# Final norm of the second token half ahead of the last product: weights on ScalarE, factor on VectorE for two tiles at once

## The chip, the cores and the metric

The kernel runs on one core of a Trainium2 chip. TensorE (PE in the rows) multiplies matrices, VectorE (DVE), ScalarE (ACT) and GpSimd (POOL) work on tiles, and SyncE (SP) issues most transfers. The engines run by themselves and wait for each other on semaphores. The metric is the device time of one execution in microseconds (us), as the median of several runs; lower is better.

## The reference, cut to what matters

Two groups of tokens, 512 of a prompt and 64 of a sample, go through two layers of a transformer trunk. Each layer ends in a gated product with a residual sum, and after the last layer one norm ends the trunk:

```python
def rmsnorm(x, g):
    xf = x.astype(jnp.float32)
    y = xf * lax.rsqrt(jnp.mean(xf * xf, axis=-1, keepdims=True) + EPS)
    return (y * g.astype(jnp.float32)).astype(x.dtype)
...
    gate, up = jnp.split(rmsnorm(x, g_ffn) @ w_gate_up, 2, axis=-1)
    return x + (jax.nn.silu(gate) * up) @ w_down
...
    y_prompt = rmsnorm(xp, g_final)
    y_sample = rmsnorm(xs, g_final)
```

A row has 1024 features (D_MODEL). The change touches only the last norm, the one with `g_final`.

## The kernel before

The residual stream `x` stays in on-chip memory for the whole run, turned so that features are on the 128 partitions: 8 tiles (KT) of 128 features, each with 576 tokens (TOK = 64 + 512). A token half is 288 columns (HALF): half 0 is columns 0 to 287, half 1 the rest. Every engine has one queue of instructions in the order in which the code of its block is written, and no engine takes an instruction past one that waits.

**The last stage.** The down product of a layer runs in three chunks. In a chunk there are 4 pairs of output tiles (m = 0 to 3), and each pair is computed by 7 products of half the size on each side (a Strassen-like scheme, r = 0 to 6), so a chunk has 28 products, counted here as p = 7m + r from 0 to 27. In the last chunk of the last layer a product is 12 matmuls of 288 columns (`down`, L985 to L1015): 4 pieces of the sum, each in three passes of split numbers. For each product ScalarE makes the high part of the weights (`d_high`, L1274: for some r a copy into PSUM, `acc`, ahead of it), VectorE the low part (`d_low`, L1621), both three products ahead, and after the product VectorE adds the result into `x` (`d_add`, L1631), which counts the semaphore `x_added`. VectorE's loop (L1647) takes d_add(p) and then d_low(p+3). TensorE begins a product when its low part is there (`dlo_made`) and when earlier sums have been read out of the bank it adds to (L992 to L1001): product r = 6 waits for d_add of r = 4, product r = 4 for d_add of r = 2.

**The squares for the final norm.** When both halves of a tile of `x` are complete, ScalarE squares it (`split_new` calls `split_x`, L1294 and L1072): tiles 0 to 5 whole, after the weights of products 9, 12, 16, 19, 23 and 26 (d_high runs three ahead, so these are the loop's steps p = 6, 9, 13, 16, 20, 23). GpSimd adds the squares into `sumsq`. Tiles 6 and 7 are complete only with the last pair's products, and are squared by halves in `last_squares` (L1298): tile 6 half 0 (after d_add 24), tile 7 half 1 (after 25), tile 6 half 1 (after 26), tile 7 half 0 (after 27, the last product).

**The norm itself.** TensorE sums the squares over partitions with a matmul against a constant 1/1024 matrix (`mean_of`, L980): for half 1 `sumsq`, then tile 7 and tile 6; for half 0 `sumsq`, then tile 6 and tile 7. Only the first of these six (half 1, `sumsq`) stands ahead of product 27; the other five stand behind it (L1028 to L1034). ScalarE then takes Ln and Exp of each half's mean to get the factor `rstd` (L1335 to L1340, half 1 first), VectorE multiplies `x` by the weight `gain` and the factor, one tile and half at a time (L1667 to L1672, 8 instructions for half 1, 8 for half 0), and SyncE stores two tiles of a half at once (L573 to L576, 8 stores of 288 KB).

Of the kernel before, what the change touches and what calls it, by code (L numbers as in the profile page):

```python
# [32 lines left out]
ACT = mybir.ActivationFunctionType  # L33
AX = mybir.AxisListType.X

P = 128
# [4 lines left out]
DEPTH = 2  # L41
# [9 lines left out]
TOK = DEC + SEQ  # L51
HALF = TOK // 2
KT = D_MODEL // P
# [45 lines left out]
def build(nc, x_t, mem_t, w_mkv, w_in, w_f, w_out, w_gu, w_dn, gains, b_f, ck, cv, clf, cmk, cmv,  # L99
# [8 lines left out]
    x = sb("x", [P, KT, TOK])  # L108
# [6 lines left out]
    gain = sb("gain", [P, 7 * KT])  # L115
    mk = sb("mk", [P, DEPTH, MEM_PAIRS, N_MEM])
    mv = sb("mv", [P, DEPTH, MEM_PAIRS, MB * P])
    rstd = sb("rstd", [P, TOK])
    sumsq = sb("sumsq", [P, TOK])
    work_a = sb("work_a", [P, 2, TOK])  # L120
    work_b = sb("work_b", [P, 2, TOK])
    work_c = sb("work_c", [P, 2, TOK])
# [73 lines left out]
    sem = lambda name: ctx.enter_context(nc.semaphore(name))  # L196
# [12 lines left out]
    score_ready = sem("score_ready")  # L209
# [47 lines left out]
    tail_new = sem("tail_new")  # L257
    tail_hi = sem("tail_hi")
    tail_lo = sem("tail_lo")
    y_made = sem("y_made")  # L260
    y_stored = sem("y_stored")
    cum_dram = nc.dram_tensor("cum_dram", (HEADS, PAST + TOK), F32).ap()
# [445 lines left out]
    def _(pe):  # L708
# [232 lines left out]
        for layer in range(DEPTH):  # L941
            s0, t0 = layer_slab(layer), layer_tile(layer)

            product(s0, t0, 0, 0, xg_hi, xg_lo,
                    before=lambda k: pe.wait_ge(xlo_made, KT * 2 * layer + k + 1))
            if layer == 0:
                turn_mem(MKV_SLABS - 1)
            norm_sum(2 * layer, LAYER_USE[layer])
            if layer == 0:

                pe.wait_ge(wf_lo_made, 1)
                pe.wait_ge(score_free, LAYER_USE[layer] + 2)
                for h in range(2):
                    for k in range(KT):
                        parts = ((wf_hi, xg_hi), (wf_hi, xg_lo), (wf_lo, xg_hi))
                        for n, (w, a) in enumerate(parts):
                            mm = pe.matmul(score[0:HEADS, h, 0:HALF], w[:, k * HEADS:(k + 1) * HEADS],
                                           a[:, k, h * HALF:(h + 1) * HALF],
                                           start=(k == 0 and n == 0), stop=(k == KT - 1 and n == 2))
                    mm.then_inc(score_ready, 1)  # L960
            product(s0 + 1, t0 + 1, 1, 1, xg_hi, xg_lo)
            pe.wait_ge(zeroed, (5, 14)[layer])
            pe.wait_ge(masks_made, 1)
            calls(pe, layer, attention)


            so, to = s0 + IN_TILES, t0 + IN_TILES
            with pe.Fori(1, OUT_TILES // 2) as i:
                for j in range(2):
                    product(i * 2 + (so + j), i * 2 + (to + j), j, j, o_hi, o_lo)  # L970


            sg, tg = so + OUT_TILES, to + OUT_TILES
            product(sg, tg, 0, 0, xg_hi, xg_lo,
                    before=lambda k: pe.wait_ge(xlo_made, KT * (2 * layer + 1) + k + 1))
            norm_sum(2 * layer + 1, attn_use(layer, ATTNS))
            for j in range(1, 4):
                product(sg + j, tg + j, j % 2, j % 2, xg_hi, xg_lo)

            def mean_of(h, squares, first, last):  # L980
                bank = turned if h else score[:, 0, :]
                return pe.matmul(bank[:, 0:HALF], mean, squares[:, h * HALF:(h + 1) * HALF], start=first, stop=last,
                                 skip_group_check=True)

            def down(chunk, m):  # L985

                pair, kts = d_pair(layer, chunk, m), CHUNKS[chunk] // 2
                for r in range(PRODUCTS):
                    n = pair * PRODUCTS + r
                    bank, f = d_bank(pair, r), F_OF[r]  # L990
                    pe.wait_ge(dlo_made, n + 1)
                    if r == 0:  # L992
                        at_least(pe, x_added, (pair - 1) * PRODUCTS)
                    elif r == 1:
                        at_least(pe, x_added, (pair - 1) * PRODUCTS + 6)
                    elif r == 2:
                        pe.wait_ge(x_added, pair * PRODUCTS + 1)
                    elif r == 4:
                        pe.wait_ge(x_added, pair * PRODUCTS + 3)
                    elif r == 6:  # L1000
                        pe.wait_ge(x_added, pair * PRODUCTS + 5)  # L1001
                        if pair == DEPTH * len(CHUNKS) * OUT_PAIRS - 1:

                            pe.wait_ge(sq_added, (KT - 1) * 2 * DEPTH + KT - 3)
                            mean_of(1, sumsq[:, :], True, False)
                    for k in range(kts):
                        if m == 0 and r == 0:
                            pe.wait_ge(flo_made, layer * FT + CHUNK0[chunk] + 2 * k + 1)
                        if m == 0 and r > 1 and k == kts - 1:
                            pe.wait_ge(tail_lo, tail(layer, chunk) + r - 1)  # L1010
                        hi, lo = (w[:, n % RING, k * P:(k + 1) * P] for w in (d_hi, d_lo))
                        for q, (w, a) in enumerate(((hi, f_hi), (hi, f_lo), (lo, f_hi))):
                            mm = pe.matmul(bank, w, a[:, f, k, :], start=(k == 0 and q == 0 and r in (0, 1, 3)),  # L1013
                                           stop=(k == kts - 1 and q == 2), skip_group_check=True)
                    mm.then_inc(d_done, 1)  # L1015

            for chunk, count in enumerate(CHUNKS):
                first, last = max(1, CHUNK0[chunk] // 2), (CHUNK0[chunk] + count) // 2
                with pe.Fori(first, last) as i:
                    for j in range(4):  # L1020
                        product(i * 4 + (sg + j), i * 4 + (tg + j), j % 2, j % 2, xg_hi, xg_lo)
                if chunk == 0:
                    pe.wait_ge(score_free, attn_use(layer, ATTNS) + 2)
                    pe.wait_ge(turned_free, 2 * DEPTH + (layer + 1) * LAYER_ROUNDS)
                for m in range(OUT_PAIRS):
                    down(chunk, m)

        pe.wait_ge(sq_made, KT * 2 * DEPTH + KT + 1)  # L1028
        mean_of(1, work_c[:, 0, :], False, False)
        mean_of(1, work_c[:, 1, :], False, True).then_inc(score_ready, 1)  # L1030
        mean_of(0, sumsq[:, :], True, False)
        mean_of(0, work_c[:, 0, :], False, False)
        pe.wait_ge(sq_made, KT * 2 * DEPTH + KT + 2)
        mean_of(0, work_c[:, 1, :], False, True).then_inc(score_ready, 1)  # L1034

# [2 lines left out]
    def _(act):  # L1038
# [20 lines left out]
        def split_x(norm, m, g):  # L1059

            if norm % 2:
                act.wait_ge(x_new, KT * (norm // 2) + m + 1)
            elif norm:
                last = d_pair(norm // 2 - 1, len(CHUNKS) - 1, m // 2)
                act.wait_ge(x_added, last * PRODUCTS + 6 + m % 2)
            if g is not None:
                act.activation(xg_hi[:, m, :], x[:, m, :], ACT.Copy,
                               scale=gain[:, g * KT + m:g * KT + m + 1]).then_inc(xhi_made, 1)
            if m > 2:
                act.wait_ge(sq_added, (KT - 1) * norm + m - 2)  # L1070
            square = sumsq[:, :] if m == 0 else work_c[:, m % 2, :]
            act.activation(square, x[:, m, :], ACT.Square).then_inc(sq_made, 1)  # L1072
# [147 lines left out]
        for layer in range(DEPTH):  # L1220
# [53 lines left out]
            def d_high(chunk, p):  # L1274
# [14 lines left out]
                if copy is not None:  # L1289
                    act.activation(copy[:, 0:cols], d_weight(pair, r)[:, 0:cols], ACT.Copy)  # L1290
                act.activation(d_hi[:, n % RING, 0:cols], d_weight(pair, r)[:, 0:cols], ACT.Copy) \  # L1291
                    .then_inc(dhi_made, 1)

            def split_new(m):  # L1294

                split_x(2 * layer + 2, m, 1 if layer == 0 else None)

            def last_squares(blocks):  # L1298

                base = (DEPTH * len(CHUNKS) * OUT_PAIRS - 1) * PRODUCTS  # L1300
                for m, h, added in blocks:
                    cols = slice(h * HALF, (h + 1) * HALF)
                    act.wait_ge(x_added, base + added)
                    act.wait_ge(sq_added, (KT - 1) * 2 * DEPTH + m - 2)
                    act.activation(work_c[:, m % 2, cols], x[:, m, cols], ACT.Square).then_inc(sq_made, 1)

            act.wait_ge(kv_stored, 32 * PAIRS * (layer + 1))
            for chunk, count in enumerate(CHUNKS):
# [35 lines left out]
    def _(dve):  # L1344
# [321 lines left out]
                        x_low(2 * layer + 2, n, 1)  # L1666
        for i, cols in enumerate((slice(HALF, TOK), slice(0, HALF))):  # L1667
            dve.wait_ge(rstd_made, 2 * DEPTH + 2 + i)
            for k in range(KT):
                dve.scalar_tensor_tensor(out=x[:, k, cols], in0=x[:, k, cols],  # L1670
                                         scalar=gain[:, 6 * KT + k:6 * KT + k + 1], in1=rstd[:, cols],
                                         op0=ALU.mult, op1=ALU.mult).then_inc(y_made, 1)  # L1672

    ctx.close()

# [105 lines left out]
```

## Time and profile before

| what | value |
|---|---|
| median of 3 runs | 1452.5 us (1452.03 to 1453.01) |
| the profiled execution: its time | 1452.33 us |
| its span, first to last instruction | 1450.5 us |
| mean granted TensorE clock | 0.996 of full speed |
| busy: PE, DVE, ACT, POOL | 1406.3, 856.0, 681.5, 525.6 us |
| the last VectorE line (L1670): 16 instructions | 7.0 us, at the very end |

The span leaves out 1.8 us of the execution's own time, ahead of its first and behind its last instruction. A busy time says how long an engine worked at all, not whether anything waited for it; what the end of the run waited for is read from the order of the last instructions.

### The profile page before, as it was taken

The numbers are of one execution on the slowest core, as the hardware profiler recorded it, in microseconds if no ns is written. First come the engines' busy times: TensorE is split into PE (matmuls) and PEld (weight loads), VectorE is DVE, ScalarE is ACT, GpSimd is POOL, SyncE is SP. The second block draws the span as 40 slices with busy tenths as digits, with TensorE's granted clock in tenths as the row PEclk, the third lists the DMA queues.
The fourth block names the chain that finished last, engine by engine and source line by source line (L and its number), as shares of the span: only waits on it lengthen the run. The fifth ranks groups of instructions, "written<-read, shape, count | busy, mean of one in ns | idle before, by whom it ended". The sixth has DMA issues, their size and how long they took to land.

```text
span 1450.5 us, 25922 instructions
## 1 busy us (share of the span) xinstructions
PE 1406.3 (97%) x10252; PEld 1324.3 (91%) x10252; DVE 856.0 (59%) x1392; ACT 681.5 (47%) x1289; POOL 525.6 (36%) x292
## 2 busy tenths in 40 slices
PE   6899999999999999999999999989999999999997
PEld 5778888799999999999987888869999999999997
DVE  7655555423575567466765666672266555755666
ACT  5544444433352336223745777774324422542355
POOL 2512122054443353345551122113544434433444
PEclk9999999999999999999999999999999999999999
DMA  6224333122231232123221222211223223222313
GB/s 265 76 86 138 100 120 112 46 87 86 97 92 62 87 116 88 59 78 119 73 79 60 84 87 92 83 46 59 87 74 104 72 87 110 80 73 82 107 52 102
DMA packets 50462, 130.69 MB, mean 90 GB/s; under 512 B 5532, under 2 KB 13724, under 8 KB 50240
## 3 DMA queue, kind: packets, MB, share of 16 engines
q1 hardware_dynamic: 45712, 121.23, 25.3%
q10 hardware_dynamic: 4656, 8.21, 1.6%
q8 instruction: 58, 0.95, 0.3%
q14 instruction: 36, 0.29, 0.1%
HBM read 118.85 MB, written 10.57 MB: 89 GB/s over the span
## 4 chain that ended last, share of the span: by engine, by line
PE 86%; DVE 7%; ACT 4%; issue 1%; DVEq 1%; DMA 0%; POOL 0%; ACTq 0%; SPq 0%; POOLq 0%
PE acc L716 60%; PE score L1013 9%; PE out_ps L1013 4%; PE turned L821 3%; PE out_ps L850 2%; PE turned L1013 2%; PE score L783 1%; PE score L798 1%; ACT w_hi L1048 1%; DVE work_b L1466 1%; PE out_ps L861 1%; PE score L810 1%; DVE work_c L1436 1%; DVE d_lo L1628 1%; DVE f_lo L1618 0%
## 5 line engine op out<-in xcount | busy, mean ns | idle before, releaser
L590 POOL TENSOR_TENSOR w_lo<-w_raw,w_hi 128x1024 fp32r<-128x1024 f32 x142 | 345.3, 2432 | 656.9 <-ACT w_hi L1048 638.7
L716 PE MATMUL acc<-xg_hi,w_hi 128*128 128x288 f32 x2048 | 451.4, 302 | 0.8 <-POOL w_lo L590 0.8
L716 PE MATMUL acc<-xg_hi,w_lo 128*128 128x288 f32 x2048 | 438.6, 296 | 0.0
L716 PE MATMUL acc<-xg_lo,w_hi 128*128 128x288 f32 x2048 | 438.0, 296 | 0.0
L716 PEld LDWEIGHTS acc<-xg_hi,w_hi 128*128 128x128 f32 x2048 | 327.9, 189 | 16.6 <-issue 13.4
L716 PEld LDWEIGHTS acc<-xg_hi,w_lo 128*128 128x128 f32 x2048 | 329.7, 189 | 0.0
L716 PEld LDWEIGHTS acc<-xg_lo,w_hi 128*128 128x128 f32 x2048 | 329.2, 188 | 0.0
L1048 ACT ACTIVATE w_hi<-w_raw 128x1024 fp32r<-128x1024 f32 x146 | 154.4, 1058 | 363.4 <-PE acc L716 360.9
L1581 DVE TENSOR_TENSOR work_b<-work_b,rstd 128x576 f32<-128x576 f32 x44 | 94.5, 2148 | 39.5 <-ACT work_b L1255 39.5
L1013 PE MATMUL score<-f_hi,d_hi 128*128 128x288 f32 x352 | 104.8, 298 | 2.5 <-DVE x L1637 2.1
L1013 PE MATMUL score<-f_lo,d_hi 128*128 128x288 f32 x352 | 103.8, 295 | 0.0
L1013 PE MATMUL score<-f_hi,d_lo 128*128 128x288 f32 x352 | 103.7, 294 | 0.0
L1147 ACT ACTIVATE pt<-turned 128x256 f32<-128x256 f32 (+3 forms) x128 | 53.9, 421 | 104.6 <-PE turned L821 103.2
L1607 DVE TENSOR_TENSOR f_lo<-f_new,f_hi 128x576 fp32r<-128x576 f32 (+1 forms) x38 | 73.2, 1926 | 40.2 <-ACT f_hi L1266 40.2
L1628 DVE TENSOR_TENSOR d_lo<-acc,d_hi 128x512 fp32r<-128x512 f32 (+1 forms) x108 | 69.6, 645 | 40.5 <-ACT d_hi L1291 40.3
L599 POOL TENSOR_TENSOR sumsq<-sumsq,work_c 128x576 f32<-128x576 f32 x33 | 48.8, 1479 | 121.5 <-ACT work_c L1072 119.8
L1402 DVE TENSOR_TENSOR work_a<-acc,rstd 128x576 f32<-128x576 f32 x44 | 33.2, 755 | 75.5 <-PE acc L716 62.1
L1595 DVE TENSOR_TENSOR f_new<-acc,work_b 128x576 f32<-128x576 f32 x38 | 28.8, 757 | 82.3 <-PE acc L716 82.3
L821 PE MATMUL turned<-cst,work_b 128*128 128x128 f32 x372 | 67.9, 277 | 6.2 <-DVE work_b L1466 4.0
L1013 PEld LDWEIGHTS score<-f_hi,d_hi 128*128 128x128 f32 x352 | 66.0, 188 | 4.4 <-issue 2.2
L1013 PEld LDWEIGHTS score<-f_hi,d_lo 128*128 128x128 f32 x352 | 66.2, 188 | 0.0
L1013 PEld LDWEIGHTS score<-f_lo,d_hi 128*128 128x128 f32 x352 | 66.1, 188 | 0.1
(185 smaller groups left out, 2370.9 us busy)
## 6 DMA issues: line engine op xcount, KB each, us to landing
w_raw<-in_w_gu SPq DMA_DIRECT2D x88, 512.0 KB, 3.5
w_raw<-in_w_in SPq DMA_DIRECT2D x40, 512.0 KB, 3.5
w_raw<-in_w_out SPq DMA_DIRECT2D x16, 512.0 KB, 3.5
d_raw<-in_w_dn SPq DMA_DIRECT2D x16, 512.0 KB, 3.7
d_raw<-in_w_dn SPq DMA_DIRECT2D x32, 256.0 KB, 2.7
out_k_o<-kb ACTq DMA_DIRECT2D x12, 288.0 KB, 2.3
out_v_o<-vf_z ACTq DMA_DIRECT2D x12, 288.0 KB, 2.9
kb<-in_ck SPq DMA_DIRECT2D x12, 256.0 KB, 2.5
```

What stands on the lines that cost most here:

```text
L590: pool.tensor_tensor(w_lo[par][:, 0:cols], raw(s, par, cols), w_hi[par][:, 0:cols].bitcast(F32), ALU.subtract).then_inc(wlo_made, 1)
L599: pool.tensor_tensor(sumsq[:, :], sumsq[:, :], work_c[:, m % 2, :], ALU.add) \
L716: mm = pe.matmul(acc[:, tpar, h, 0:c1 - c0], w[par][:, k * P:(k + 1) * P], a[:, c0:c1], start=first and n == 0, stop=last and n == 2)
L821: mm = pe.transpose(turned[:, j * P:(j + 1) * P], tile[:, j * P:(j + 1) * P], ident)
L850: mm = pe.matmul(out_ps[rows, c0:SEQ], val, pt[hd][:, j, c0:SEQ], start=(j == 0), stop=(j == count - 1), skip_group_check=True)
L1013: mm = pe.matmul(bank, w, a[:, f, k, :], start=(k == 0 and q == 0 and r in (0, 1, 3)), stop=(k == kts - 1 and q == 2), skip_group_check=True)
L1048: act.activation(w_hi[par][:, 0:cols], raw(s, par, cols), ACT.Copy).then_inc(whi_made, 1)
L1147: act.activation(out, src, ACT.Copy).then_inc(turned_free, 1)
L1402: last = dve.tensor_tensor(halves(out), src, halves(rstd[rows, :]), ALU.mult)
L1581: dve.tensor_tensor(work_b[:, 0, :], work_b[:, 0, :], rstd[:, :], ALU.mult)
L1607: dve.tensor_tensor(f_lo[:, own, i, :], src, f_hi[:, own, i, :].bitcast(F32), ALU.subtract) .then_inc(flo_made, 1)
L1628: dve.tensor_tensor(d_lo[:, n % RING, 0:cols], whole[:, 0:cols], d_hi[:, n % RING, 0:cols].bitcast(F32), ALU.subtract).then_inc(dlo_made, 1)
```

## The change

It has three parts. TensorE's means for half 1 and two of three for half 0 move from behind the last product to ahead of its matmuls, where they wait for the squares of tile 6 half 0, tile 7 half 1 and tile 6 half 1. ScalarE multiplies each tile of `x` in place by its final weights right after squaring it (`gained`: 6 whole tiles of 576 columns and 4 halves of 288), with a drain between. VectorE's 16 instructions at the end, each with weight and factor on 288 columns, become 8 that multiply two tiles (2 x 288 columns) by the factor alone.

```diff
@@ TensorE, in down(), ahead of the matmuls of product 27
                             pe.wait_ge(sq_added, (KT - 1) * 2 * DEPTH + KT - 3)
                             mean_of(1, sumsq[:, :], True, False)
+                            mean_of(0, sumsq[:, :], True, False)
+                            pe.wait_ge(sq_made, KT * 2 * DEPTH + KT - 1)
+                            mean_of(0, work_c[:, 0, :], False, False)
+                            pe.wait_ge(sq_made, KT * 2 * DEPTH + KT)
+                            mean_of(1, work_c[:, 1, :], False, False)
+                            pe.wait_ge(sq_made, KT * 2 * DEPTH + KT + 1)
+                            mean_of(1, work_c[:, 0, :], False, True).then_inc(score_ready, 1)
...
-        pe.wait_ge(sq_made, KT * 2 * DEPTH + KT + 1)
-        mean_of(1, work_c[:, 0, :], False, False)
-        mean_of(1, work_c[:, 1, :], False, True).then_inc(score_ready, 1)
-        mean_of(0, sumsq[:, :], True, False)
-        mean_of(0, work_c[:, 0, :], False, False)
         pe.wait_ge(sq_made, KT * 2 * DEPTH + KT + 2)
         mean_of(0, work_c[:, 1, :], False, True).then_inc(score_ready, 1)
@@ ScalarE
+            def gained(m, cols):
+                act.activation(x[:, m, cols], x[:, m, cols], ACT.Copy,
+                               scale=gain[:, 6 * KT + m:6 * KT + m + 1]).then_inc(x_gained, 1)
+
             def split_new(m):
 
                 split_x(2 * layer + 2, m, 1 if layer == 0 else None)
+                if layer == DEPTH - 1:
+                    act.drain()
+                    gained(m, slice(0, TOK))
...
                     act.activation(work_c[:, m % 2, cols], x[:, m, cols], ACT.Square).then_inc(sq_made, 1)
+                    act.drain()
+                    gained(m, cols)
@@ VectorE, the end
             dve.wait_ge(rstd_made, 2 * DEPTH + 2 + i)
-            for k in range(KT):
-                dve.scalar_tensor_tensor(out=x[:, k, cols], in0=x[:, k, cols],
-                                         scalar=gain[:, 6 * KT + k:6 * KT + k + 1], in1=rstd[:, cols],
-                                         op0=ALU.mult, op1=ALU.mult).then_inc(y_made, 1)
+            dve.wait_ge(x_gained, KT + 1 + i)
+            for m in range(KT // 2):
+                pair = x[:, 2 * m:2 * m + 2, cols]
+                dve.tensor_tensor(pair, pair, rstd[:, cols].rearrange("p (a c) -> p a c", a=1).to_broadcast([P, 2, HALF]),
+                                  ALU.mult).then_inc(y_made, 2)
```

TensorE's queue at the end, from the last matmul of product 26 (bank `out_ps`) over product 27 (bank `score`); `cst` holds the 1/1024 matrix, the `turned` bank takes half 1 and the `score` bank half 0. Before:

```order
L1013 MATMUL out_ps<-f_hi,d_lo 128x288
L982 MATMUL turned<-sumsq,cst 128x288 [waits sq_added,x_added,dlo_made]
L1013 MATMUL score<-f_hi,d_hi 128x288
...
L1013 MATMUL score<-f_hi,d_lo 128x288
L982 MATMUL turned<-work_c,cst 128x288 [waits sq_made]
L982 MATMUL turned<-work_c,cst 128x288
L982 MATMUL score<-sumsq,cst 128x288
L982 MATMUL score<-work_c,cst 128x288
L982 MATMUL score<-work_c,cst 128x288 [waits sq_made]
```

And in the changed kernel:

```order
L1021 MATMUL out_ps<-f_hi,d_lo 128x288
L983 MATMUL turned<-sumsq,cst 128x288 [waits sq_added,x_added,dlo_made]
L983 MATMUL score<-sumsq,cst 128x288
L983 MATMUL score<-work_c,cst 128x288 [waits sq_made]
L983 MATMUL turned<-work_c,cst 128x288 [waits sq_made] x2
L1021 MATMUL score<-f_hi,d_hi 128x288
...
L1021 MATMUL score<-f_hi,d_lo 128x288
L983 MATMUL score<-work_c,cst 128x288 [waits sq_made]
```

Four more means, three of them with waits for ScalarE's squares, now stand ahead of product 27's matmuls; one is left behind it.

ScalarE's queue in the middle of the last chunk, from the weights of product 12 over the square of tile 1 to the weights of product 13. Before:

```order
L1290 ACTIVATE acc<-d_sum 128x512 [waits sums_made,d_done]
L1291 ACTIVATE d_hi<-d_sum 128x512
L1072 ACTIVATE work_c<-x 128x576 [waits x_added]
L1290 ACTIVATE acc<-d_raw 128x512 [waits d_in2,d_done]
L1291 ACTIVATE d_hi<-d_raw 128x512
```

And in the changed kernel, the same place:

```order
L1293 ACTIVATE acc<-d_sum 128x512 [waits sums_made,d_done]
L1294 ACTIVATE d_hi<-d_sum 128x512
L1075 ACTIVATE work_c<-x 128x576 [waits x_added]
L1298 ACTIVATE x<-x,gain 128x576
L1293 ACTIVATE acc<-d_raw 128x512 [waits d_in2,d_done]
L1294 ACTIVATE d_hi<-d_raw 128x512
```

One instruction of 576 columns (and a drain, which the list leaves out) now stands between the square and the weights of product 13; the same happens at the five other whole tiles.

ScalarE's last instructions in the changed kernel, from the last half square of tile 6 on:

```order
L1315 ACTIVATE work_c<-x 128x288 [waits sq_added,x_added]
L1298 ACTIVATE x<-x,gain 128x288
L1315 ACTIVATE work_c<-x 128x288 [waits sq_added,x_added]
L1298 ACTIVATE x<-x,gain 128x288
L1350 ACTIVATE rstd<-turned,eps 128x288 [waits score_ready]
L1352 ACTIVATE rstd<-rstd 128x288
```

The Ln of half 1 (from `turned`) still stands behind the square of tile 7 half 0, which waits for the sum of product 27, and now behind that tile's weight multiplication too.

## Rows read from the trace of the kernel before

**Rows 1.** The page's first part: busy time, share and instructions of each engine.

```profile
PE 1406.3 (97%) x10252; PEld 1324.3 (91%) x10252; DVE 856.0 (59%) x1392; ACT 681.5 (47%) x1289; POOL 525.6 (36%) x292
```

**Rows 2.** The chain that ended last, at its end: start us, us, what.

```profile
1436.81 0.49 PE turned L982 x2
...
1438.87 0.98 PE turned L982 x4
...
1439.88 0.50 ACT rstd L1338
...
1440.45 0.45 ACT rstd L1340
...
1440.93 2.23 DVE x L1670 x5
```

**Rows 3.** Timeline of VectorE: start, duration, line, operation, [idle before <- releaser].

```profile
717.91 0.45 DVE L1637 TENSOR_TENSOR x<-score,x 128x288 f32<-128x288 f32 x1
...
1412.45 0.69 DVE L1628 TENSOR_TENSOR d_lo<-acc,d_hi 128x512 fp32r<-128x512 f32 x1 [0.56 <-ACT d_hi L1291]
1413.06 0.45 DVE L1637 TENSOR_TENSOR x<-score,x 128x288 f32<-128x288 f32 x1
...
1434.85 0.69 DVE L1628 TENSOR_TENSOR d_lo<-acc,d_hi 128x512 fp32r<-128x512 f32 x1 [0.56 <-ACT d_hi L1291]
1435.46 0.45 DVE L1637 TENSOR_TENSOR x<-score,x 128x288 f32<-128x288 f32 x1
...
1438.91 0.46 DVE L1637 TENSOR_TENSOR x<-score,x 128x288 f32<-128x288 f32 x1 [1.61 <-PE score L1013]
1440.93 6.96 DVE L1670 SCALAR_TENSOR_TENSOR x<-x,gain,rstd 128x288 f32<-128x288 f32 x16 [1.56 <-ACT rstd L1340]
```

**Rows 4.** Timeline of ScalarE around tile 1's square and at the end.

```profile
1410.70 0.67 ACT L1072 ACTIVATE work_c<-x 128x576 f32<-128x576 f32 x1
1411.28 0.58 ACT L1290 ACTIVATE acc<-d_raw 128x512 f32<-128x512 f32 x1
1411.80 0.62 ACT L1291 ACTIVATE d_hi<-d_raw 128x512 fp32r<-128x512 f32 x1
...
1439.40 0.44 ACT L1305 ACTIVATE work_c<-x 128x288 f32<-128x288 f32 x1 [1.62 <-DVE x L1637]
```

**Rows 5.** Timeline of TensorE: layer 0's product 16, layer 1's product 13, the first mean.

```profile
718.50 0.37 PE L1013 MATMUL score<-f_hi,d_hi 128*128 128x288 f32 x1 [0.45 <-DVE x L1637]
718.71 0.29 PE L1013 MATMUL score<-f_lo,d_hi 128*128 128x288 f32 x1
...
1414.25 0.30 PE L1013 MATMUL score<-f_hi,d_hi 128*128 128x288 f32 x1
1414.38 0.29 PE L1013 MATMUL score<-f_lo,d_hi 128*128 128x288 f32 x1
...
1436.64 0.65 PE L982 MATMUL turned<-sumsq,cst 128*128 128x288 f32 x2
```

**Rows 6.** Instructions by line: duration in ns, min/median/max, first and last start.

```profile
L1067 ACT ACTIVATE xg_hi<-x,gain x32: 757/762/779, 27.8 to 1032.2; 128x576 fp32r<-128x576 f32 x32
L1272 ACT ACTIVATE f_hi<-f_new x30: 426/444/447, 408.5 to 1399.9; 128x288 fp32r<-128x288 f32 x30
L1581 DVE TENSOR_TENSOR work_b<-work_b,rstd x44: 758/2476/2489, 340.8 to 1388.8; 128x576 f32<-128x576 f32 x44
L1600 DVE TENSOR_TENSOR f_new<-f_new x16: 757/759/759, 357.1 to 1368.9; 128x576 f32<-128x576 f32 x16
...
L576 SPq DMA_DIRECT2D out_y_t<-x x8: 372/373/395, 1441.9 to 1447.9; - x8
```

**Rows 7.** A window at the end: its length, then busy PE, PEld, DVE, ACT, POOL, clock, DMA share, GB/s.

```profile
1444.00:1445.00 1.00, 0.00 (x0) 0.00 (x0) 1.00 (x4) 0.00 (x0) 0.00 (x0) 1.00 1.02 357
```

**Rows 8.** SyncE's timeline at the end: the eight stores.

```profile
1441.90 6.38 SPq L576 DMA_DIRECT2D out_y_t<-x  x8
```

**Rows 9.** DMA queue from 1441.0 to 1450.5 us: packets, MB, share of 16 engines.

```profile
q1 hardware_dynamic: 2176, 2.36, 71.1%
```

More of the change, by code:

```diff
@@ L259, in build @@
     tail_lo = sem("tail_lo")
+    x_gained = sem("x_gained")
     y_made = sem("y_made")
```

## The prediction

> **What bounds the kernel now.** I read the page's busy times first: TensorE is at work 97% of the span [rows 1], so up to the last product only work that TensorE waits for can move the time. The change leaves the first 1400 us alone, so the second view is the end of the chain of waits. There each step releases the next: the mean ahead of product 27, product 27, VectorE's sum of it at 1438.91 [rows 3], ScalarE's square at 1439.40 [rows 4], Ln at 1439.88, Exp at 1440.45, VectorE's norm from 1440.93 [rows 2]. The means behind product 27 (1438.87, x4 passes) run beside the sum and the square, so they cost little now.
>
> The third view is what follows 1440.93. VectorE runs 16 instructions in 6.96 us without a break [rows 3], 0.43 us apart, and SyncE's first store is issued at 1441.90, the last starting 6.38 - 0.37 us later [rows 6, 8], so one every 0.859 us. The transfers of these 8 stores take 71.1% of a 9.5 us window [rows 9], 6.75 us or 0.844 us each, and in the middle of it the DMA share is 1.02 at 357 GB/s [rows 7]. So VectorE and the DMA engines run at nearly the same pace: shortening VectorE's part alone gives nearly nothing, and only the moment of the first store counts.
>
> **VectorE's last pass.** A tensor_tensor of 576 columns, one operand broadcast, takes 0.757 to 0.759 us with both operands in on-chip memory [rows 6]. Its other price is 2.48 us (median at L1581) while GpSimd works; here GpSimd is idle [rows 7], so I take 0.76, some 0.67 apart (a VectorE instruction starts some 0.08 before the end of the one ahead of it [rows 3]). Eight take about 5.4 us in place of 6.96. The first two tiles are done 0.78 us after the start (with 0.02 to the store's issue) in place of 0.97 (1440.93 to 1441.90): **-0.19**. After that the store queue sets the pace: 7 x (0.859 - 0.844) = **-0.10**. If the stores could follow VectorE, it would be 7 x (0.859 - 0.67) = -1.3; if they don't speed up at all, 0. I take -0.10 since the DMA share is full. The Trainium skill ("DMA: Bandwidth & Descriptors", Where 436 GB/s comes from) gives some 358 GB/s as one core's limit to its outer memory; by that a store of 0.295 MB would take 0.82 us, as an estimate from that page, and the term would be -0.25. The window's 357 GB/s agrees.
>
> **Whether half 1 can start early.** It can't. VectorE's queue holds the sum of product 27 ahead of the norm, and ScalarE's queue holds the square of tile 7 half 0, which waits for that same sum, ahead of half 1's Ln (the order rows). Taking half 1's mean ahead of product 27 therefore releases nothing sooner. What the five steps after it cost is as before, and everything that makes product 27 late makes the end late.
>
> **The means ahead of product 27.** Five means stand there in place of one. One takes 0.49 us of TensorE [rows 2]; four more are **+1.95** if nothing else waits. The squares that the last three wait for are asked for 1.0, 1.5 and 1.95 us after the first mean begins; whether they are there is counted below, at tile 5. What is left behind product 27 (one mean) isn't on the path to half 1.
>
> **The multiplications on ScalarE, whole tiles.** An instruction with a weight per partition on 576 columns takes 0.762 us [rows 6] and the next starts some 0.09 before its end, as the square's 0.67 becomes 0.58 from start to start [rows 4]. A drain costs that overlap and 0.07 (Ln 1439.88 + 0.50 to Exp 1440.45 [rows 2]). So what follows a square comes 0.67 + 0.07 + 0.67 = 1.41 us after its start in place of 0.58: +0.83. Who waits for that? At tile 1: the weights of product 13, VectorE's low part, then VectorE's sum of product 11, queued behind the low part, ending at 1413.06 + 0.45 = 1413.51 [rows 3]; product 13 (r = 6) waits for that sum and starts at 1414.25 [rows 5]. From such a sum to TensorE's start it takes 0.14 (718.36 to 718.50 in layer 0 [rows 3, 5]), so there is room for 1414.25 - 1413.51 - 0.14 = 0.60, and TensorE would wait 0.23. A start after a wait also costs 0.08 more (718.50 to 718.71 in place of 0.13 [rows 5]). That is 0.31, and the same at tile 3 for product 20: **+0.62**. At tiles 0, 2 and 4 the late weights are those of an r = 3 product, which waits only for its low part: in the same timelines the low part would end 0.14 us ahead of need after the delay, so I take no wait there; a delay 0.2 longer would add a wait of some 0.1 at each.
>
> At tile 5 the late weights are those of product 27. The sum of product 25 (1435.46, 0.45 long, right behind the low part [rows 3]) moves by 0.62 + 0.83 to end near 1437.36; TensorE, which needs it ahead of the means, would be at 1436.64 + 0.62 = 1437.26 [rows 5] and gets it at 1437.50: 0.24 and the restart, **+0.32**. The means then run from 1437.58. ScalarE squares tile 7 half 1 when that sum is there (1437.4), multiplies it, and comes to tile 6 half 1 some 0.95 later (square, drain, multiplication, counted as in the next part), near 1438.4, done at 1438.8; its mean, the fifth, begins at 1437.58 + 1.95 = 1439.5. So the squares make no wait of their own; 0.7 us are to spare.
>
> **The multiplication of tile 7 half 0** stands between its square and half 1's Ln. On 288 columns without a weight such an instruction takes 0.444 [rows 6]; the weight adds 0.762 - 0.67 = 0.09, the overlap with the next takes 0.09 off. Ln started 0.48 us after the square's start [rows 2, 4]; now 0.44 + 0.07 + 0.44 = 0.95: **+0.47**. Its bounds are 0 (if Ln didn't wait) and 0.6 (no overlap).
>
> **The sum.** 0.62 + 0.32 + 1.95 + 0.47 - 0.19 - 0.10 = +3.07. On the profiled execution's own time, 1452.33, that is 1455.4; the profiled execution is 0.17 below the median of 1452.5, so against the median it is 2.9 us, or 0.20%. That is at the bound of what a measurement of this kernel tells from no change (0.2%, 2.9 us), so the size decides the class though the sign doesn't.
>
> **The rivals.** (1) *ScalarE's multiplications hide.* ScalarE has idle time between the weights, and VectorE waits 0.56 for them [rows 3]; if the delay is below 0.60, the waits at products 13, 20 and 27 go: 1455.4 - 0.94 = 1454.5. Against it is the count of 0.83, row by row. (2) *The stores speed up* once several are queued: at two thirds of the difference to VectorE's pace, 7 x 0.1 = 0.7 less: 1454.7. Against it is the full DMA share. (3) *The other side: VectorE's shorter pass decides.* If the squares and means fit in time in which TensorE's results are not needed, so that product 27 is not late, and the stores follow VectorE at 0.67 us, the end comes 0.19 + 1.3 earlier: 1450.8. It decides only if half 1's Ln starts before the sum of product 27, which frees the first store before 1441.9; ScalarE's order forbids that. (4) *More waits.* If what follows a square is late by 1.1 us rather than 0.83, products 10, 17 and 24 wait too (some 0.2 each with the restart) and products 13, 20 and 27 wait 0.27 more each: 1455.4 + 1.4 = 1456.8.
>
> **How the numbers follow.** The forecast (all six terms within some 0.4 us) gets 0.59, rival 1 0.17, rival 2 0.09, rival 3 0.04, rival 4 0.11. The likeliest time is 1455.4. The range takes in rivals 1 and 2 with a little more, and part of rival 4: 1453.8 to 1456.5. Slower by over 0.2% (above 1455.4) is half of the forecast's chance and all of rival 4's with a little added, less for a small error common to the three waits: 0.43. Faster by over 0.2% (below 1449.6) needs even more than rival 3: 0.02. Within 0.2% is the rest, 0.55.
>
> **What would show it.** In the changed trace TensorE should wait for VectorE's sum ahead of product 13 and of product 20 (some 0.2 us each) and not ahead of products 10, 17 and 24; five means, ten passes some 0.24 apart, should stand ahead of product 27; the sum of product 27 should start near 1441.8 in place of 1438.91; half 1's Ln should start some 0.95 us after the square of tile 7 half 0, though its mean was ready long before; VectorE's 8 instructions should begin near 1444.3 and be done in 5.4 us; and the stores should be issued faster than they land, the time to landing growing from one to the next, with the DMA share near 1. I am wrong if product 27 is not late, if half 1's norm begins before product 27's sum, or if the stores run at VectorE's 0.67 us.

## The result, and the profile after

The changed kernel takes 1455.03 us (median of 22 runs) against 1452.18 us of the kernel before in the same sessions (22 runs): ratio 1.0018, 95% interval 1.0011 to 1.0024. It is slower by 2.85 us, and its span in the profiled execution is 1453.3 us against 1450.5. The prediction was 1455.4 us and +2.9 us over the median, in a range that holds the time. The ratio lies within 0.2%, to which the prediction gave 0.55, though its interval reaches past that bound.

The profiled executions of both kernels begin the last chunk at the same time: its first matmul starts at 1393.46 us before and at 1393.45 after. So their times behind it can be compared as they stand, and the whole difference of the spans, 2.8 us, lies in the last 57 us. The chain that ended last, in the changed kernel (start us, us, what), answers to [rows 2]:

```profile
1412.80 1.60 PE out_ps L1021 x12
1414.40 0.10 issue
1414.50 3.43 PE score L1021 x24
...
1425.92 0.10 issue
1426.03 3.43 PE score L1021 x24
...
1437.46 0.06 issue
1437.51 0.72 PE turned L983 x2
1438.24 0.97 PE score L983 x4
1439.21 0.97 PE turned L983 x4
1440.18 1.61 PE score L1021 x12
...
1441.81 0.47 DVE x L1649
...
1442.82 0.53 ACT x L1298
```

Three breaks ("issue") stand where TensorE waited: ahead of products 13 and 20, and ahead of the means. Product 13 with the next one is a single piece in the chain of the kernel before:

```profile
1414.41 3.20 PE score L1013 x24
```

It takes 3.43 us now, and with the break the two are 0.32 us longer; the same holds at product 20. Then come five means, ten passes, before product 27. The sum of product 27 starts at 1441.81 in place of 1438.91 [rows 3], and ScalarE's weight multiplication (L1298) has a place in the chain. VectorE's timeline of the changed kernel, around product 13, around product 27's weights and at the end:

```profile
1413.29 0.69 DVE L1640 TENSOR_TENSOR d_lo<-acc,d_hi 128x512 fp32r<-128x512 f32 x1 [1.42 <-ACT d_hi L1294]
1413.90 0.45 DVE L1649 TENSOR_TENSOR x<-score,x 128x288 f32<-128x288 f32 x1
...
1436.36 0.69 DVE L1640 TENSOR_TENSOR d_lo<-acc,d_hi 128x512 fp32r<-128x512 f32 x1 [1.42 <-ACT d_hi L1294]
1436.96 0.45 DVE L1649 TENSOR_TENSOR x<-score,x 128x288 f32<-128x288 f32 x1
...
1444.34 5.44 DVE L1684 TENSOR_TENSOR x<-x,rstd 128x576 f32<-128x576 f32 x8 [2.08 <-ACT rstd L1352]
```

Its wait for ScalarE's weights grew from 0.56 [rows 3] to 1.42 us, and the sum of product 11 ends at 1414.35 in place of 1413.51. And ScalarE's timeline, at tile 1 and at the last half tile:

```profile
1410.69 0.67 ACT L1075 ACTIVATE work_c<-x 128x576 f32<-128x576 f32 x1
1411.44 0.78 ACT L1298 ACTIVATE x<-x,gain 128x576 f32<-128x576 f32 x1
1412.13 0.58 ACT L1293 ACTIVATE acc<-d_raw 128x512 f32<-128x512 f32 x1
...
1442.30 0.44 ACT L1315 ACTIVATE work_c<-x 128x288 f32<-128x288 f32 x1 [2.84 <-DVE x L1649]
1442.82 0.53 ACT L1298 ACTIVATE x<-x,gain 128x288 f32<-128x288 f32 x1
1443.26 0.48 ACT L1350 ACTIVATE rstd<-turned,eps 128x288 f32<-128x288 f32 x1
```

The weights of product 13 start 1.44 us after the square in place of 0.58 [rows 4]; half 1's Ln starts 0.96 us after the last square in place of 0.48. Last, the stores: SyncE's issues, the time from issue to landing of the eight (the first line of the two is of the kernel before), and a window of 1 us with the DMA share and GB/s at its end, from three views.

```profile
1445.13 5.09 SPq L577 DMA_DIRECT2D out_y_t<-x  x8
```

```profile
DMA to landing us min/median/max: 2.2/2.2/2.2
DMA to landing us min/median/max: 2.3/2.7/3.1
```

```profile
1448.00:1449.00 1.00, 0.00 (x0) 0.00 (x0) 1.00 (x2) 0.00 (x0) 0.00 (x0) 0.50 1.08 381
```

The first store is issued 3.23 us later than before [rows 8], the last only 1.94 us later ((5.09 - 0.37) against (6.38 - 0.37) behind the first). They are now issued 0.67 us apart and land later and later after their issue, the first after 2.3 us and the last after 3.1, so the DMA engines set the pace; but they move 381 GB/s where before it was 357 at most [rows 7]. In the kernel before, all eight landed 2.2 us after their issue: no store shows a wait for the one ahead of it, so the 0.859 us between them was VectorE's pace, two instructions of 0.43.

### The profile page after: what moved, and what is told of

It is laid out like the page before. It is cut to its first block, busy times and chain, and to the rows that moved or that the text cites. A ratio compares the mean times of both kernels' runs of the same rounds, so it can differ in the third digit from the quotient of the medians.

```text
span 1453.3 us, 25936 instructions
## 1 busy us (share of the span) xinstructions
PE 1407.1 (97%) x10252; PEld 1324.2 (91%) x10252; DVE 852.1 (59%) x1384; ACT 687.4 (47%) x1299; POOL 525.2 (36%) x292
## 4 chain that ended last, share of the span: by engine, by line
PE 86%; DVE 7%; ACT 4%; issue 1%; DVEq 1%; DMA 0%; ACTq 0%; POOL 0%; SPq 0%; POOLq 0%
PE acc L717 59%; PE score L1021 9%; PE out_ps L1021 4%; PE turned L822 3%; PE out_ps L851 2%; PE turned L1021 2%; PE score L784 1%; PE score L799 1%; ACT w_hi L1051 1%; DVE work_b L1478 1%; PE out_ps L862 1%; DVE work_c L1448 1%; PE score L811 1%; PE score L958 0%; DMA m_raw<-in_mem_t 0%
```

## The experiments

A single execution begins the last chunk some 1 us earlier or later than another of the same program, so the table counts from the first matmul of that chunk to the end of the span, for the profiled execution of each kernel. The ratio is that of the timed runs to the kernel before in the same session, with its 95% interval. A span is given to 0.1 us, so the second decimal of a difference says nothing. Code that is the same takes the same time here: from the first matmul of the chunk to half 1's Ln it is 46.42 us in the kernel before, and 46.45 in pass_alone and in stores_queued (below), which differ from it only behind that point.

| kernel | chunk starts, span ends (us) | between | against before | ratio of the runs |
|---|---|---|---|---|
| before | 1393.46, 1450.5 | 57.04 | | |
| the change | 1393.45, 1453.3 | 59.85 | +2.81 | 1.0018 [1.0011, 1.0024] |
| means_behind | 1393.00, 1450.9 | 57.90 | +0.86 | 1.0005 [0.9996, 1.0014] |
| means_alone | 1392.96, 1451.8 | 58.84 | +1.80 | 1.0012 [1.0003, 1.0021] |
| weights_later | 1393.48, 1452.4 | 58.92 | +1.88 | 1.0011 [1.0002, 1.0020] |
| last_weights_later | 1393.69, 1453.0 | 59.31 | +2.27 | 1.0013 [1.0004, 1.0022] |
| pass_alone | 1392.73, 1449.3 | 56.57 | -0.47 | 0.9996 [0.9987, 1.0005] |
| half1_first | 1393.23, 1450.4 | 57.17 | +0.13 | 1.0001 [0.9992, 1.0010] |
| best | 1391.68, 1447.4 | 55.72 | -1.32 | 0.9992 [0.9983, 1.0001] |

The intervals are about 0.0009 (1.3 us) wide to each side, so terms smaller than that are read from the traces; every interval holds the difference of its trace.

**means_behind: TensorE's part undone.**

```diff
--- the change, down(), ahead of product 27
-                            mean_of(0, sumsq[:, :], True, False)
...
-                            mean_of(1, work_c[:, 0, :], False, True).then_inc(score_ready, 1)
--- behind the last product
+        pe.wait_ge(sq_made, KT * 2 * DEPTH + KT + 1)
+        mean_of(1, work_c[:, 0, :], False, False)
+        mean_of(1, work_c[:, 1, :], False, True).then_inc(score_ready, 1)
+        mean_of(0, sumsq[:, :], True, False)
+        mean_of(0, work_c[:, 0, :], False, False)
```

> The change with TensorE's part undone: only the first mean stands ahead of product 27, the other five behind it, as in the kernel before; weights on ScalarE and VectorE's pass over two tiles stay. Theory (each term of the prediction's sum stands by itself): product 27 is late only by ScalarE's delay (0.65 by then, and 0.3 at product 25's sum), not by four means (1.95), so VectorE's sum of product 27 starts near 1439.85 and its norm near 1442.4; the end is 1.9 us earlier than in the change, some 0.8 to 0.9 us later than before (ratio 1.0006). Rival (the means run in time that TensorE has to wait through anyway, the loss is ScalarE's): the end stays 2.8 us later than before (1.0019).

Measured: 1.95 us less than the change (+0.86 in place of +2.81), the theory's size. The chain in this kernel, from product 26 to the sum of product 27:

```profile
1437.02 0.06 issue
1437.07 0.72 PE turned L983 x2
1437.80 1.59 PE score L1014 x12
...
1439.41 0.47 DVE x L1647
```

The wait ahead of the first mean is still there, as the theory has it; four means fewer stand behind it. They don't run in time that is lost anyway.

**means_alone: TensorE's part by itself**, in the kernel before.

```diff
--- before, down(), ahead of product 27
                             mean_of(1, sumsq[:, :], True, False)
+                            mean_of(0, sumsq[:, :], True, False)
...
+                            mean_of(1, work_c[:, 0, :], False, True).then_inc(score_ready, 1)
--- behind the last product
-        pe.wait_ge(sq_made, KT * 2 * DEPTH + KT + 1)
...
-        mean_of(0, work_c[:, 0, :], False, False)
```

> The kernel before with TensorE's part alone: five means ahead of product 27; no weights on ScalarE, VectorE's 16 instructions as before. Theory: four means of 0.49 us make product 27 1.95 us late, and the squares they wait for are there in time; Ln of half 1 then follows the square of tile 7 half 0 after 0.35 us in place of 0.48, so the norm starts 1.8 us later, near 1442.75, and the run is 1.8 us longer (ratio 1.0012). Rival (hidden means): no difference (1.0000). Second rival (the early mean lets half 1 start early, as the change's title says): the norm starts before the sum of product 27, at 1439.5 or earlier, and the run is 1 us shorter.

Measured: +1.80. The chain of this kernel, and ScalarE's Ln of half 1:

```profile
1436.31 0.48 PE turned L982 x2
1436.80 0.97 PE score L982 x4
1437.77 0.97 PE turned L982 x4
1438.73 1.60 PE score L1020 x12
...
1440.35 0.47 DVE x L1639
```

```profile
1441.20 0.48 ACT L1340 ACTIVATE rstd<-turned,eps 128x288 f32<-128x288 f32 x1
```

No break stands between the means and product 27, so the squares are in time. Half 1's mean was complete at about 1438.7, yet Ln began at 1441.20, behind the square of tile 7 half 0: being early by itself starts nothing. All that it gives is 0.13 us: Ln no longer waits for its mean and follows the start of the square after 0.35 us in place of 0.48. The second rival (1 us shorter) falls.

**weights_later: the six whole-tile multiplications elsewhere in ScalarE's queue.**

```diff
--- the change, ScalarE: split_new, and the loop over products
-                if layer == DEPTH - 1:
-                    act.drain()
-                    gained(m, slice(0, TOK))
...
                         elif r == 2 and m:
                             split_new(2 * m - 1)
+                        elif layer == DEPTH - 1 and r in (1, 5) and m:
+                            act.drain()
+                            gained(2 * m - 2 + r // 5, slice(0, TOK))
```

> The change with the six whole-tile weight multiplications moved on in ScalarE's queue, to the places where it waits 0.96 us for a product (two or three products later); all else as in the change. Theory (what makes TensorE wait at products 13, 20 and ahead of the means is that they stand between a square and the next weights): no wait there, first mean at 1436.64 in place of 1437.51, product 27's sum near 1440.9, the end 0.9 us earlier than in the change, 1.9 us later than before (ratio 1.0013). Rival (the waits come from something else in the change, such as contention of ScalarE's extra reads and writes of x with VectorE): they stay, and the time is that of the change (1.0019).

Measured: +1.88, 0.93 us less than the change. The chain of this kernel:

```profile
1435.90 0.93 PE out_ps L1021 x7
1436.83 0.49 PE turned L983 x2
```

Product 26 runs into the first mean without a break, and the first mean is back at 0.49 us from its 0.72 behind a wait. Products 13 and 20 with the ones behind them take 3.20 us each in this chain, as before. From the chunk's first matmul to the sum of product 27 it is 47.40 us, against 47.39 in means_alone, which has no multiplications: here the six cost TensorE nothing. They are the same in number and size; only their place made TensorE wait.

**last_weights_later: one multiplication behind half 1's Ln and Exp.**

```diff
--- the change, last_squares and the factors behind it
                     act.activation(work_c[:, m % 2, cols], x[:, m, cols], ACT.Square).then_inc(sq_made, 1)
-                    act.drain()
-                    gained(m, cols)
+                    if added < 7:
+                        act.drain()
+                        gained(m, cols)
...
             act.activation(out, out, ACT.Exp, scale=-0.5).then_inc(rstd_made, 1)
+            if h:
+                act.activation(x[:, KT - 1, 0:HALF], x[:, KT - 1, 0:HALF], ACT.Copy,
+                               scale=gain[:, 7 * KT - 1:7 * KT]).then_inc(x_gained, 1)
```

> The change with one multiplication moved: that of tile 7 half 0 stands behind half 1's Ln and Exp in place of ahead of them. Theory: Ln starts some 0.35 us after that square's start in place of 0.96, so VectorE's norm starts 0.5 to 0.6 us earlier than in the change (near 1443.8), and since the stores set the pace from then on, the end is earlier by the same (ratio to before 1.0015). Rival (half 0's factor, late by the multiplication, is the next to be waited for): the stores of half 0 come later and the end doesn't move (1.0019).

Measured: +2.27, 0.54 us less than the change. ScalarE in this kernel:

```profile
1442.58 0.44 ACT L1315 ACTIVATE work_c<-x 128x288 f32<-128x288 f32 x1 [2.83 <-DVE x L1653]
1442.93 0.48 ACT L1351 ACTIVATE rstd<-turned,eps 128x288 f32<-128x288 f32 x1
```

Ln follows the start of the square after 0.35 us, and VectorE's pass of 5.44 us then ran without a break: half 0's factor is not the next to be waited for.

**pass_alone: VectorE's last pass by itself** (the final weights are left out).

```diff
--- before, VectorE, the end
-            for k in range(KT):
-                dve.scalar_tensor_tensor(out=x[:, k, cols], in0=x[:, k, cols],
...
+            for m in range(KT // 2):
+                pair = x[:, 2 * m:2 * m + 2, cols]
+                dve.tensor_tensor(pair, pair, rstd[:, cols].rearrange("p (a c) -> p a c", a=1).to_broadcast([P, 2, HALF]),
+                                  ALU.mult).then_inc(y_made, 2)
```

> The kernel before with VectorE's last pass alone changed: eight instructions over two tiles with the factor; the final weights are left out altogether (no multiplication by them anywhere). Theory as predicted: first store 0.19 us earlier, stores at the DMA engines' pace, 0.844 us each: 0.3 us shorter in all. Theory as the change's trace shows it (stores that queue up run closer together, 8 of them in 6.4 us in place of 6.9): 0.6 to 0.7 us shorter (ratio 0.9996). Rival (VectorE's pace sets the end): 1.5 us shorter (0.9990).

Measured: -0.47, between the two theories and far from the rival's -1.5. The first store was issued 48.35 us behind the chunk's start against 48.44 before, so only 0.1 us of the expected 0.19 was won there (VectorE began 0.1 later); the other 0.4 is in the stores. A window of it:

```profile
1447.00:1448.00 1.00, 0.00 (x0) 0.00 (x0) 0.00 (x0) 0.00 (x0) 0.00 (x0) 0.50 1.09 391
```

**stores_queued: what the DMA engines do with a full queue.**

```diff
--- before, SyncE, the end
-                sp.wait_ge(y_made, i * KT + 2 * m + 2)
+                sp.wait_ge(y_made, 2 * KT)
```

> The kernel before with all eight stores held back until VectorE has finished all 16 instructions (1447.9), then issued one behind the other, 0.37 us each: what the DMA engines do with a full queue. Theory from the change's trace: the last lands some 2.2 + 7 x 0.78 = 7.7 us after the first issue, the DMA share above 1.05. The prediction's value: 2.2 + 7 x 0.844 = 8.1 us.

Measured, in a single execution: the first issue at 1448.01, the end of the span at 1456.2. Between the last landing and the end of the span lie 0.4 us in the kernel before (1447.9 + 2.2 to 1450.5), so the last landed near 1455.8, 7.8 us behind the first issue; the theory said 7.7, the prediction's value 8.1. The issues did not come 0.37 us apart as expected: one took 0.39 us at first and over 0.7 from the fifth on, as SyncE's line shows. It and two windows:

```profile
L576 SPq DMA_DIRECT2D out_y_t<-x x8: 394/608/731, 1448.0 to 1452.4; - x8
```

```profile
1450.00:1451.00 1.00, 0.00 (x0) 0.00 (x0) 0.00 (x0) 0.00 (x0) 0.00 (x0) 0.50 1.08 379
1451.00:1452.00 1.00, 0.00 (x0) 0.00 (x0) 0.00 (x0) 0.00 (x0) 0.00 (x0) 0.50 1.08 383
```

VectorE is idle here, so the 379 to 383 GB/s and the share above 1 are the DMA engines' own pace when the next store is already issued.

**half1_first: the queues reordered so that half 1 does start early.**

```diff
--- the change, ScalarE, last_squares
                 for m, h, added in blocks:
...
+                    if added == 7:
+                        last_factor(0, 1)
--- VectorE, ahead of the sum of product 27
+                    if layer == DEPTH - 1 and chunk == len(CHUNKS) - 1 and p == CHUNK_PRODUCTS - 1:
+                        dve.wait_ge(rstd_made, 2 * DEPTH + 2)
+                        dve.wait_ge(x_gained, KT + 1)
+                        scaled(0, slice(HALF, TOK))
                     d_add(chunk, p)
```

Here `last_factor(0, 1)` is half 1's Ln and Exp, and `scaled(0, ...)` VectorE's instruction for the first two tiles of half 1.

> The change completed: ScalarE takes Ln and Exp of half 1 ahead of the square of tile 7 half 0, and VectorE multiplies the first two tiles of half 1 ahead of the sum of product 27, the rest behind it. Theory (the queue order on ScalarE and VectorE is what kept half 1 from starting early): Ln at about 1440.0, VectorE's first pair at 1441.0, first store near 1441.8 in place of 1445.13, and the end 3.3 us earlier than in the change, so level with before (ratio 0.9997 to 1.0001). Rival (the end depends on half 0, which waits for product 27 in any case): half 0's pairs start when their factor comes, near 1444.4, the stores run dry between the halves, and the gain on the change is 1.5 us or less (1.0009 or more).

Measured: +0.13, level with before, 2.7 us less than the change where 3.3 were expected. VectorE in this kernel, and a window behind the first store:

```profile
1441.10 0.76 DVE L1363 TENSOR_TENSOR x<-x,rstd 128x576 f32<-128x576 f32 x1 [3.37 <-ACT rstd L1058]
1441.77 0.45 DVE L1658 TENSOR_TENSOR x<-score,x 128x288 f32<-128x288 f32 x1
1442.14 2.09 DVE L1363 TENSOR_TENSOR x<-x,rstd 128x576 f32<-128x576 f32 x3
1444.64 2.77 DVE L1363 TENSOR_TENSOR x<-x,rstd 128x576 f32<-128x576 f32 x4 [0.42 <-issue]
```

```profile
1443.00:1444.00 1.00, 0.51 (x2) 0.05 (x1) 1.00 (x2) 0.77 (x2) 0.00 (x0) 1.00 0.78 282
```

The first pair is done ahead of the sum of product 27, as the change's title has it, and the first store goes out at 1441.88. The rival has a part in it: behind the first pair stands the sum of product 27, and the DMA share is 0.78 in the window shown; VectorE waits 0.42 us between the halves, and the share falls to 0.91 in the window 1446 to 1447. From the first issue to the end of the span it takes 8.5 us in place of the change's 8.2. That is a few tenths of a microsecond; by the rival the whole gain on the change would have been 1.5 us or less.

**best: the version to which these point.** As half1_first, and: only half 1's three means ahead of product 27, half 0's three behind it, the weights of tiles 0 to 4 as in weights_later, and those of tile 5, of tile 6 half 0 and of tile 7 half 1 each behind the square that comes next (these moves are left out below).

```diff
--- half1_first, down(), ahead of product 27
-                            mean_of(0, sumsq[:, :], True, False)
-                            pe.wait_ge(sq_made, KT * 2 * DEPTH + KT - 1)
-                            mean_of(0, work_c[:, 0, :], False, False)
...
--- behind the last product
+        mean_of(0, sumsq[:, :], True, False)
+        mean_of(0, work_c[:, 0, :], False, False)
```

> What the theory makes of it: only half 1's three means ahead of product 27, half 0's three behind it beside VectorE's sum and ScalarE's square; Ln and Exp of half 1 ahead of the last square; whole-tile weights where ScalarE waits anyway, the half-tile ones behind the next square where they can; VectorE's first pair of half 1 ahead of the sum of product 27. Theory: product 27 starts 1.2 us later than before, but the first store goes out near 1440.4 in place of 1441.90 and the stores then run at 0.78 us each: 1.8 to 2.0 us shorter than before (ratio 0.9987). Rival (product 27's delay comes back in half 0): the stores run dry and it is level with before (1.0000).

Measured: -1.32 us against before, and 4.1 less than the change, but short of the 1.8 to 2.0 expected. The ratio's interval ends at 1.0001, so the runs alone don't quite tell it from the kernel before. The first store was issued 47.14 us behind the chunk's start (1438.82), 1.30 earlier than before; the rest of the way to the end took as long as before (8.6 us from the first issue to the end of the span in both), where 0.4 us less were expected. Two windows of it:

```profile
1440.00:1441.00 1.00, 0.44 (x2) 0.00 (x0) 1.00 (x2) 0.75 (x2) 0.00 (x0) 1.00 0.77 280
...
1443.00:1444.00 1.00, 0.00 (x0) 0.00 (x0) 1.00 (x3) 0.00 (x0) 0.00 (x0) 0.50 0.91 309
```

The stores run dry twice: behind the first one, while VectorE takes the sum of product 27, and between the halves, while half 0's factor is made. So the rival is part of it here: what half 0 needs from product 27 gives some 0.4 us back. The shares in the two windows are 0.31 and 0.17 short of the 1.08 that several stores in the queue gave above.

## Why the prediction was right

| term of the sum | predicted | measured | read from |
|---|---|---|---|
| waits at products 13 and 20 | +0.62 | +0.65 | product 26 ends at 1437.46 in place of 1436.81 in the chains; gone in weights_later |
| wait for product 25's sum, and restart | +0.32 | +0.29 | the first mean at 1437.51 in place of 1436.64 [rows 5], less the 0.65; and 0.07 in its length; gone in weights_later |
| four means | +1.95 | +1.96 | the rest of 2.90 at product 27's sum; 1.95 in means_behind |
| last multiplication ahead of Ln | +0.47 | +0.48 | 0.96 for 0.48; 0.54 in last_weights_later |
| first store | -0.19 | -0.18 | 0.79 for 0.97 |
| stores' pace | -0.10 | -0.4 | 7.8 us from first issue to last landing in place of 8.2 |
| sum | +3.07 | +2.8 | the spans: 1453.3 and 1450.5 |

**Half 1 could not start early.** Ln began at 1443.26 though its mean was complete near 1440.2, because the last square stood ahead of it on ScalarE; half1_first, which changes nothing but that order and VectorE's, has the first store 3 us sooner and is level with the kernel before. So this step decided that the change lost: with the order put right, the loss of 2.8 us is gone, though no gain comes of it.

**The waits on ScalarE's side** came at the two products that were named, and only there: products 10, 17 and 24 show no break. The delay of 0.86 us (1.44 for 0.58) was 0.03 more than counted, mostly since the multiplication takes 0.78 us, not 0.762. That products 18 and 25 did not wait either was in part luck. They are r = 4 and wait for the sums of products 16 and 23, which stand in VectorE's queue behind low parts that the delay also moved; the prediction looked only at the low parts of the r = 3 products. The last section shows what saved them.

**The mis-sized term is the stores' pace.** The prediction took 0.844 us, the time that a store's packets took, as the least time of a store. It is not: with the next store already in the queue, the DMA share counts 1.07 to 1.09, over 1, so packets overlap, and eight stores take 0.4 us less in all. stores_queued shows it without any other work. The Trainium skill's figure that was weighed against it ("DMA: Bandwidth & Descriptors", Where 436 GB/s comes from: about 358 GB/s for one core's traffic with its outer memory) does not hold as a limit here: 369 to 391 GB/s were measured over whole microseconds in which the share was 1.07 or more. The same page's section Measured gives 425 GB/s for loads of 16 MB by a core whose neighbour is idle.

**The rivals.** Hidden multiplications (1) falls: the waits are in the chain. Stores that speed up (2) was right in kind, at 0.3 us beyond the sum's term in place of 0.7. The gain from VectorE's shorter pass (3) falls in the change and by itself is 0.47 us, not 1.5. More waits (4) did not occur.

## What to carry to other kernels

Taking a result early is worth next to nothing (0.13 us here) while its consumer stands in its engine's queue behind something late: look at the order of every engine on the way, not at the one that was moved. Work that is put ahead of the last product on the engine that sets the pace costs its full length, and work put on an idle engine costs too when it stands between an input and what the busy engine waits for; two or three places further on the same instructions were free. Where two paces look level, here VectorE's pass and the stores, shortening one gives only what the other can follow. The time to landing says which of the two led: it was the same for all eight stores in the kernel before, so the stores were following, and their own pace could not be read there. A separate run of the other with a full queue is then worth its time ahead of the sum.

## What was not expected of the hardware

Stores of 288 KB with rows of 1152 bytes ran at 0.86 us each while they were issued that far apart and each landed 2.2 us after its issue, and near 0.8 us each (379 to 383 GB/s) with several issued ahead, though the DMA share was already 1.0 at the slower pace: a share of 1 did not mean that the engines were full.

Two of VectorE's low parts, those that read `d_sum` and `d_hi` and not the PSUM copy `acc`, took 1.33 us in the kernel before where GpSimd worked beside them (at 1419.91 and 1431.11); in the changed kernel the same two, later by the delay, began just as GpSimd was done and took 0.68 us (at 1421.00 and 1432.53). The first of them and GpSimd's instruction, before and after, with the sum of product 16 behind it after:

```profile
1419.25 1.44 POOL L599 TENSOR_TENSOR sumsq<-sumsq,work_c 128x576 f32<-128x576 f32 x1
1419.91 1.33 DVE L1628 TENSOR_TENSOR d_lo<-d_sum,d_hi 128x512 fp32r<-128x512 f32 x1
...
1419.57 1.43 POOL L600 TENSOR_TENSOR sumsq<-sumsq,work_c 128x576 f32<-128x576 f32 x1
1421.00 0.68 DVE L1640 TENSOR_TENSOR d_lo<-d_sum,d_hi 128x512 fp32r<-128x512 f32 x1
1421.60 0.45 DVE L1649 TENSOR_TENSOR x<-score,x 128x288 f32<-128x288 f32 x1
```

So part of the delay that ScalarE caused was paid back there, which no term of the sum had. At 1.33 us the sum of product 16 would have ended at 1422.70 in place of 1422.05, and product 18, which needs it 0.14 us ahead and began at 1422.56, would have waited some 0.3 us; the same holds for product 25. This is an estimate from these rows; no run shows it.
